# Two transformer blocks on one core: all gate products of the second block in split parts

## The edit

The gate steps of slabs 0 and 1 become exact products as well, so all eight half slabs of the gates are split. Three of them (slab 0 and the first half of slab 1) are split in the stage of the shift tiles: high parts by ScalarE after its work of q = 5, 6, 7, low parts by VectorE in q = 6, 7, 8. The other five are split in the gate stage; the first of these takes the place of the split of the rows, which is gone, since the parts of the rows made for the shift tiles are now kept. Their whole, used by the key columns, is laid elsewhere. Steps of all slabs now go in the order of the exact ones, and ScalarE no longer waits for `gates_half`. The split of the first half of the output slab moves back: on ScalarE behind the last gate rows, on VectorE from before `h_full` to before `bonus_full`.

```diff
-    m.n1_hi = over("n1_hi", area_at, after_lat + 5 * PAIRS * T, KD, T)
+    m.n1_hi = over("n1_hi", hT_at, 0, KD, T)
+    m.n1 = view(KD, T, at=after_lat + 3 * PAIRS * T)
-    m.gate_hi = over("gate_hi", extra_at, 0, SLAB // 2)
+    m.gate_hi = (over("gate_hi0", area_at, 16384, SLAB // 2), over("gate_hi1", area_at, after_lat + 5 * PAIRS * T, SLAB // 2),
+                 over("gate_hi2", extra_at, 0, SLAB // 2))
...
-EXACT_GATES = 2
+EARLY_GATES = 3
 def gate_step(i):
     j, r = i // (2 * KD), i % (2 * KD)
-    if j < EXACT_GATES:
-        return j, r // KD, r % KD
     return j, r // 4 % 2, r // KD * 4 + r % 4
...
 def gate_half(m, j, h):
     slot, half = PLAN2[W_GATES + j].slot, slice(h * (SLAB // 2), (h + 1) * (SLAB // 2))
-    room = m.ring_lo[:, PLAN2[W_GATES + 1].slot]
-    hi = m.gate_hi[:, :] if (j, h) in ((2, 0), (3, 1)) else room[:, 0:SLAB // 2] if j == 2 else room[:, SLAB // 2:]
+    n = 2 * j + h
+    if n < EARLY_GATES:
+        hi = m.gate_hi[n][:, :]
+    elif n == 5:
+        hi = m.gate_hi[2][:, :]
+    else:
+        freed, part = ((0, 0), (0, 1), None, (1, 0), (1, 1))[n - EARLY_GATES]
+        hi = m.ring_lo[:, PLAN2[W_GATES + freed].slot, part * (SLAB // 2):(part + 1) * (SLAB // 2)]
     return hi, m.ring_lo[:, slot, half], m.ring[:, slot, half]
...
-            if j < EXACT_GATES:
-                if k == 0 and t == 0:
-                    landed(W_GATES + j)
-                w = slab(m, PLAN2[W_GATES + j].slot, KD, BANK)
-                ins = mm(out, m.hT[:, k, tokens], w[:, k, :], start=k == 0, stop=k == KD - 1)
-            else:
-                if k % 4 == 0 and t == 0:
-                    wait("gate_lo", 2 * (j - EXACT_GATES) + k // 4 + 2)
-                rows = [a.rearrange("p (k n) -> p k n", n=T)[:, k, tokens] for a in gate_rows_split(m)[:2]]
-                w = [a.rearrange("p (k n) -> p k n", n=BANK)[:, k % 4, :] for a in gate_half(m, j, k // 4)[:2]]
-                first, ins = exact(m, out, rows, w, k == 0, k == KD - 1)
+            half = 2 * j + k // 4
+            if k % 4 == 0 and t == 0:
+                if half < EARLY_GATES:
+                    wait("early_gate_lo", half + 1)
+                else:
+                    wait("gate_lo", half - EARLY_GATES + 1)
+            w = [a.rearrange("p (k n) -> p k n", n=BANK)[:, k % 4, :] for a in gate_half(m, j, k // 4)[:2]]
+            first, ins = exact(m, out, [a[:, k, tokens] for a in (m.n1_hi, m.n1_lo)], w, k == 0, k == KD - 1)
...
@@ scalar_second, in the loop over q
+        if 5 <= q < 8:
+            n = q - 5
+            landed2(m, act, l, W_GATES + n // 2)
+            high(m, *gate_half(m, n // 2, n % 2)).then_inc(s("early_gate_hi"), 1)
...
@@ scalar_rwkv
-    wait("n1_whole")
-    high(m, *gate_rows_split(m)).then_inc(s("gate_hi"), 1)
+    high(m, *gate_half(m, 1, 1)).then_inc(s("gate_hi"), 1)
...
-    wait("gates_half")
     high(m, *gate_half(m, 3, 1)).then_inc(s("gate_hi"), 1)
...
-    split_first_out()
     gate_rows("rest")
+    split_first_out()
...
@@ vector_second, in the loop over q
+        if 6 <= q < 9:
+            dve.wait_ge(*at("early_gate_hi", l, q - 5))
+            low(m, *gate_half(m, (q - 6) // 2, q % 2)).then_inc(s("early_gate_lo"), 1)
...
@@ vector_rwkv
-    low(m, *gate_rows_split(m)).then_inc(s("gate_lo"), 1)
+    low(m, *gate_half(m, 1, 1)).then_inc(s("gate_lo"), 1)
...
-    vector_split2(m, dve, l, H_OUT2)
     wait("h_full")
...
@@ vector_mla
+    vector_split2(m, dve, l, H_OUT2)
     dve.wait_ge(*at("bonus_full", l))
```

More of the change, by code:

```diff
@@ L380 @@
              ("state_set", 2 * (NCH - 2)), ("y_full", 2), ("y_cols", 2), ("gates_full", 2 * PAIRS), ("gates_sig", 2 * PAIRS),
-             ("gate_hi", 5), ("gate_lo", 5), ("gates_half", 1)):
+             ("early_gate_hi", 3), ("early_gate_lo", 3), ("gate_hi", 5), ("gate_lo", 5)):
     group(n, second=[(n, c)])
@@ L2902, in tensor_second @@
         for k in range(KD):
-            ins = mm(ps[:, 3 + t, QL:LAT], m.hT[:, k, tokens], keys[:, k, :], start=k == 0, stop=k == KD - 1)
+            ins = mm(ps[:, 3 + t, QL:LAT], m.n1[:, k, tokens], keys[:, k, :], start=k == 0, stop=k == KD - 1)
             if k == 0:
@@ L3127, in gates_done @@
     return sum(gate_step(i)[2] == KD - 1 for i in range(GATE_FILLS[point][1]))
-def gate_rows_split(m):
-    room = m.ring_lo[:, PLAN2[W_GATES].slot]
-    return room[:, 0:SLAB // 2], room[:, SLAB // 2:], m.hT[:, :, :].rearrange("p k n -> p (k n)")
 def gate_half(m, j, h):
     slot, half = PLAN2[W_GATES + j].slot, slice(h * (SLAB // 2), (h + 1) * (SLAB // 2))
-    room = m.ring_lo[:, PLAN2[W_GATES + 1].slot]
-    hi = m.gate_hi[:, :] if (j, h) in ((2, 0), (3, 1)) else room[:, 0:SLAB // 2] if j == 2 else room[:, SLAB // 2:]
+    n = 2 * j + h
[6 more added lines that the diff above has]
+        hi = m.ring_lo[:, PLAN2[W_GATES + freed].slot, part * (SLAB // 2):(part + 1) * (SLAB // 2)]
     return hi, m.ring_lo[:, slot, half], m.ring[:, slot, half]
@@ L3163, in fill @@
                     wait("gates_sig", n - 1)
-            if j < EXACT_GATES:
-                if k == 0 and t == 0:
-                    landed(W_GATES + j)
-                w = slab(m, PLAN2[W_GATES + j].slot, KD, BANK)
-                ins = mm(out, m.hT[:, k, tokens], w[:, k, :], start=k == 0, stop=k == KD - 1)
-            else:
-                if k % 4 == 0 and t == 0:
-                    wait("gate_lo", 2 * (j - EXACT_GATES) + k // 4 + 2)
-                rows = [a.rearrange("p (k n) -> p k n", n=T)[:, k, tokens] for a in gate_rows_split(m)[:2]]
-                w = [a.rearrange("p (k n) -> p k n", n=BANK)[:, k % 4, :] for a in gate_half(m, j, k // 4)[:2]]
-                first, ins = exact(m, out, rows, w, k == 0, k == KD - 1)
-                if j == PAIRS - 1 and k == 0 and t == 0:
-                    first.then_inc(used(W_GATES + j - 1), 1)
+            half = 2 * j + k // 4
[6 more added lines that the diff above has]
+            first, ins = exact(m, out, [a[:, k, tokens] for a in (m.n1_hi, m.n1_lo)], w, k == 0, k == KD - 1)
+            if j == PAIRS - 1 and k == 0 and t == 0:
+                first.then_inc(used(W_GATES + j - 1), 1)
             if k == KD - 1:
                 ins.then_inc(s("gates_full"), 1)
-            elif j == EXACT_GATES and t == 1 and k == 3:
-                ins.then_inc(s("gates_half"), 1)
     def turn(b, src, half):
@@ L3856, in scalar_rwkv @@
         go(m.WU[:, 4 * b:4 * b + 4, :], ps[:, b, :].rearrange("p (u n) -> p u n", n=P), ACT.Copy).then_inc(s("wu_a"), 1)
+    gate_rows("rest")
     split_first_out()
-    gate_rows("rest")
 def gpsimd_second(m, pool, l):
@@ L3944, in vector_second @@
     dve.wait_ge(*at("n1_cols_d", l))
-    v.tensor_tensor(m.hT[:, :, :], m.n1_hi[:, :, :], m.n1_lo[:, :, :], ALU.add).then_inc(s("n1_whole"), 1)
+    v.tensor_tensor(m.n1, m.n1_hi[:, :, :], m.n1_lo[:, :, :], ALU.add).then_inc(s("n1_whole"), 1)
     dve.wait_ge(*at("n1_spread", l))
```

## The program it belongs to

```python
def _mixer_block(n, cos, sin, w_in, mu_shift, ...):
    p = n @ w_in
    p_rw = p[..., :SHIFT_COLS]
    p_rw = p_rw + (_token_shift(p_rw) - p_rw) * mu_shift
    p_r, p_k, p_v, p_w, p_a, p_g = jnp.split(p_rw, rw_splits, axis=-1)
    p_mla = p[..., SHIFT_COLS:SHIFT_COLS + MLA_COLS]
    gate_a, gate_b = jnp.split(p[..., SHIFT_COLS + MLA_COLS:], 2, axis=-1)

    y_a = _rwkv7_time_mix(p_r, p_k, p_v, p_w, p_a, p_g, ...) @ w_out_rwkv
    y_b = _mla(q_lat, kv_lat, k_pe, ...) @ w_out_mla
    merged = jax.nn.sigmoid(gate_a) * y_a + jax.nn.sigmoid(gate_b) * y_b
    return merged @ w_out
```

## The kernel as it stood

| | before |
|---|---|
| measured time, median of 3 runs | 2152.17 us (2149.14 to 2154.25) |
| profiled execution, its own time | recorded as its span alone: 2150.6 us |
| PE busy | 1896.7 us (88%) |
| DVE busy | 915.6 us (43%) |
| ACT busy | 705.2 us (33%) |
| plain gate steps (L3168) | 128 matrix products in both layers, 1335.0 to 1809.6 us |
| granted TensorE clock, 1285 to 1475 us | 1.00 |

### One profiled run, no edit

How to read it: one execution, slowest core, us unless ns; L and a number is a source line. 1 busy time by engine, 2 the same in 40 slices (tenths; PEclk the granted TensorE clock), 3 DMA queues, 4 the chain that set the end, 5 groups by cost and what they waited for, 6 DMA issues and landing times.

```text
span 2150.6 us, 37589 instructions
## 1 busy us (share of the span) xinstructions
PE 1896.7 (88%) x16744; PEld 1282.8 (60%) x16744; DVE 915.6 (43%) x1340; ACT 705.2 (33%) x1023; POOL 47.3 (2%) x68
## 2 busy tenths in 40 slices
PE   9999968877768999866766689999999999999998
PEld 7897314332224785312222248677999886779996
DVE  6644201001104754101101137458676574486774
ACT  6644100000003643211111135325544453255443
POOL 2000000000000100000000000000000000000000
PEclk9999989999989999988888899999999999999999
DMA  9266999999999367999999995032853360238540
GB/s 340 98 252 254 420 423 423 425 425 424 428 428 380 120 242 325 427 428 429 428 429 429 429 400 199 4 125 95 265 196 137 123 228 4 92 107 276 185 159 20
DMA packets 142207, 592.53 MB, mean 276 GB/s; under 512 B 5840, under 2 KB 59296, under 8 KB 116720
## 3 DMA queue, kind: packets, MB, share of 16 engines
q1 hardware_dynamic: 140960, 586.68, 68.9%
q0 software_dynamic: 1104, 3.70, 0.5%
HBM read 589.30 MB, written 1.05 MB: 275 GB/s over the span
## 4 chain that ended last, share of the span: by engine, by line
PE 63%; DMA 27%; DVE 4%; ACT 2%; SPq 1%; issue 1%; DVEq 0%; POOL 0%; POOLq 0%; ACTq 0%
PE ps L654 36%; DMA ring<-in_w_up 27%; PE ps L1638 10%; PE ps L3168 3%; PE ps L3217 1%; PE ps L1672 1%; PE ps L1682 1%; PE ps L671 1%; DVE ring_lo L630 1%; PE ps L1567 1%; DMA area<-in_mem 1%; ACT slab_hi L625 1%; PE ps L1211 1%; PE ps L3315 1%; PE ps L3414 0%
## 5 line engine op out<-in xcount | busy, mean ns | idle before, releaser
L1638 PE MATMUL ps<-ring,area 128*32 128x512 f32 x1728 | 275.8, 688 | 154.0 <-DMA ring<-in_w_up 154.0
L630 DVE TENSOR_TENSOR ring_lo<-ring,slab_hi 128x2048 fp32r<-128x2048 f32 (+2 forms) x137 | 302.8, 2213 | 182.4 <-ACT slab_hi L625 182.3
L625 ACT ACTIVATE slab_hi<-ring 128x2048 fp32r<-128x2048 f32 (+2 forms) x137 | 253.3, 1851 | 254.3 <-PE ps L654 237.8
L1638 PEld LDWEIGHTS ps<-ring,area 128*32 128x32 f32 x1728 | 64.8, 124 | 323.5 <-DMA ring<-in_w_up 185.5
L654 PE MATMUL ps<-hT_hi,slab_hi 128*128 128x256 f32 x832 | 234.6, 282 | 0.5 <-DVE ring_lo L630 0.5
L654 PE MATMUL ps<-hT_hi,ring_lo 128*128 128x256 f32 x832 | 233.1, 280 | 0.0
L654 PE MATMUL ps<-hT_lo,slab_hi 128*128 128x256 f32 x832 | 232.9, 280 | 0.0
L2020 ACT ACTIVATE area<-ps 128x512 f32<-128x512 f32 x32 | 19.1, 597 | 548.3 <-PE ps L1638 507.6
L2662 DVE COPY area<-ps 128x256 f32<-128x256 f32 x32 | 13.6, 424 | 411.7 <-PE ps L1543 411.7
L1672 PE MATMUL ps<-ring,area 128*32 128x512 f32 x984 | 122.3, 617 | 55.6 <-DVE area L2693 31.0
L654 PEld LDWEIGHTS ps<-hT_hi,slab_hi 128*128 128x128 f32 x832 | 156.7, 188 | 1.3 <-DVE ring_lo L630 1.1
(11 more groups left out here) (494 smaller groups left out, 3302.7 us busy)
## 6 DMA issues: line engine op xcount, KB each, us to landing
ring<-in_w_down SPq DMA_DIRECT2D x59, 2048.0 KB, 25.5
ring<-in_w_up SPq DMA_DIRECT2D x58, 2048.0 KB, 21.2
ring<-in_w_gate SPq DMA_DIRECT2D x56, 2048.0 KB, 15.7
ring<-in_w_ffn_up SPq DMA_DIRECT2D x44, 1024.0 KB, 8.3
ring<-in_w_in SPq DMA_DIRECT2D x18, 2048.0 KB, 12.8
ring<-in_w_ffn_down SPq DMA_DIRECT2D x10, 2048.0 KB, 8.0
area<-in_w_gate SPq DMA_DIRECT2D x6, 2048.0 KB, 12.9
ring<-in_xattn_w_kv SPq DMA_DIRECT2D x4, 2048.0 KB, 17.1
```

Source lines behind the costliest of these rows:

```text
L625: return m.nc.scalar.activation(hi, whole, ACT.Copy)
L630: return m.nc.vector.tensor_tensor(lo, whole, hi, ALU.subtract)
L1638: ins = mm(ps[32 * g:32 * g + CAP, 1, :], m.tokT[:, k, :], rows[:, (g % 2) * BANK:(g % 2 + 1) * BANK], start=k == 0, stop=k == KD - 1)
```

## Timing with the edit

The kernel needs nearly the same time, 0.17% more.

| | before | changed |
|---|---|---|
| median of 20 runs each | 2152.28 us (2147.95 to 2156.47) | 2156.56 us (2151.3 to 2161.58) |
| ratio, with its 95% interval | | 1.0017 (1.0011 to 1.0023) |
| profiled span | 2150.6 us | 2154.6 us |
| PE, DVE, ACT busy | 1896.7, 915.6, 705.2 us | 1891.4, 928.8, 716.3 us |

What follows compares the result with a forecast made beforehand. The prediction took TensorE to set the pace in the gate stage. Shorter steps save 2.98 us and later VectorE inputs cost 1.51, so 1.5 us a layer, 3 us for two: 2149.2 us, range 2145 to 2154.

Steps and rivals of the forecast that it cites:

- 19 shorter steps behind the first chunk product: Gate stage, TensorE: 19 steps a layer each save 0.157 us, 2.98 us a layer, kept because the waits between have room.
- VectorE's later inputs: Ahead of the first chunk product: added low parts and a wait for ScalarE make VectorE's pair inputs 1.5 us later.
- the 13 steps ahead of the first chunk product: TensorE, before the first chunk product: their gain of about 2 us a layer becomes a wait for VectorE's pair inputs.
- three idle pieces of VectorE: VectorE's idle 1.26, 0.97 and 3.97 us before its reciprocal take up 6.20 of the added low parts' 6.87 us.
- the 0.84 us that it added for ScalarE's scaling: VectorE's last shift pair, before its reciprocal, now waits its whole 0.84 us for ScalarE's scaling.
- The output half slab's split: The first output half's low part moves into an idle gap of VectorE, at no cost.
- The way named for a slower kernel: None of VectorE's idle time before its reciprocal can be used: 7.8 us more, 2160 us; chance of slower 0.08.

## Review

### Why the prediction was wrong

The forecast was 2149.2 us, 3 us faster, from 2.98 us a layer saved by 19 shorter steps behind the first chunk product, less 1.5 us a layer for VectorE's later inputs. The kernel took 2156.56 us, 0.17% more than before (0.11 to 0.23%).

**The main cause: in the gate stage TensorE is bound by the supply of its instructions, so shorter fills save nothing there.** Its work there is groups of small products of the recurrence (the first is a chunk product, most of the others are block products), with the gate steps as fills between them. The step that failed is "the 19 steps keep their gain, the waits in between having room": the recurrence waits for masks and copies of VectorE and ScalarE, and these did have room, since behind the first chunk product none of TensorE's waits over 0.15 us in the changed kernel is for them; but the limit was another. With the shorter steps but without VectorE's added low parts the kernel took 0.05% more than before (-0.04 to 0.13%), not the 0.28% less that the steps were to bring. The stretch from the first chunk product on took 63.6 us in the first layer, at full clock throughout, and 66.9 in the second, where it took 63.6 and 66.1 before. TensorE's idle time for which the profile names no releaser was 3.2 and 5.2 us there, for 0.9 and 3.3 before, and each product group that such a wait cuts in two is itself about 0.2 us longer; in the first layer the two together, some 2.2 and 0.7 us more than before, make up the 2.98 us. In the second the clock fell once, at a cost of at most an estimated 0.5 us. Where half of the block products' instructions were left out, this idle time all but vanished, with plain steps and with shorter ones, and the shorter steps gained 3.0 us (the clock's fall taken off) and 2.7 us in the two layers. And in the kernel before, more instructions alone, at the same work and nearly the same product time, cost 3.0 us (0.14%).

The sizes fit. A block product is 128 products and 128 weight loads in the trace, 256 instructions in 1.22 us. Three plain steps are 6 products with 6 loads in 2.77 us, three exact ones 9 with 9 in 2.28. Instructions come in at about 256 per 3.7 us in this stage, so 268 of them need an estimated 3.9 us and 274 need 4.0. Block product and plain fill take 3.99 us, just enough; with the exact fill they take 3.50, and the half microsecond saved is spent waiting. The kernel before was already at this limit: a transfer of instructions every 3.7 us in the middle, and 4.2 us of such waits.

All 58 pieces of this idle time over 0.2 us, in the gate stages of the eight traces, end at a TensorE row whose number leaves the same remainder, 37, on division by 256; the waits for VectorE end at other ones. Each of the 58 ends 1.2 to 1.6 us after the end of a transfer of 16,384 bytes on the queue named "instruction", and the next transfer starts 1.1 to 1.7 us after the piece has ended. The Trainium skill states, in "Runtime: NRT & Kernel Launch" under "Instruction fetch mechanics", that an engine's instructions are refilled in blocks of 16 KiB, 256 instructions, by a DMA queue of the sequencer's own: the trace agrees (packets of 16,384 bytes, and the 256). It also says that the cost of crossing such a block is mostly hidden: here it is not, with 4.2 us of waits before and 8.3 us after, and the measurement decides.

**The low clock, which the prediction did not have.** It counted the gain of the 13 steps ahead of the first chunk product as a wait that costs nothing. That wait grew to 2.87 and 2.85 us, with VectorE late besides, and behind it the granted clock fell from 1.00 to 0.50 (1.2 of 2.4 GHz): the first fill of three took 3.84 and 4.14 us for 2.28. By itself this is 3.4 us in two layers. But instructions come in during the slow fill too: with TensorE kept busy through the wait the clock stayed up right behind it, and waits for instructions of 0.7, 1.3 and 2.5 us came instead. Behind these the clock fell after all, for 3.4 us in each layer, and in the first a fill of three took 3.84 us again. That kernel took 0.11% more than before, against 0.17%, with intervals that overlap. The low clock was mostly moved there and not taken away (6.8 us of it in the two layers, for 10.2 us), so how much of the loss is its own stays open.

**VectorE's later inputs: right in kind, a little large.** Forecast was 1.5 us a layer; the pair inputs came 1.2 us later and the first chunk product 0.9 us. Of the three idle pieces of VectorE that the prediction filled, that of 0.97 us stayed (0.98 us), which the 0.84 us that it added for ScalarE's scaling about made up for. With the added splits and plain steps the kernel took 0.06% more than before (-0.02 to 0.15%), 1.3 us in both layers, which is not clear of zero.

**Right:** the gain of the 13 steps ahead of the first chunk product became a wait there. The output half slab's split moved at no cost: from the last of the recurrence to the attention's scores the distance between the two kernels stays at 1.98 us in the first layer and 3.9 in the second.

**The sum of the parts**, both layers: 1.9 us for the later chunk product, 3.4 for the first fills at the low clock and 0.5 for the chunk products beside them, 4.1 more of waiting for instructions, less 5.96 for the shorter steps, which makes 3.9 us. The timed difference is 3.7 us. The two traces differ by 5.3 us in these stretches; of the 1.4 us left over, 0.9 lie behind the stretch in the first layer, 0.36 of it again waiting without a releaser. The rest is not settled; the 0.2 us by which a product group grows that a wait cuts in two are not in this sum. Apart, the shorter steps came to 0.05% and the added splits to 0.06%; what the 0.17% of both together has beyond that lies within the intervals.

The way named for a slower kernel, that none of VectorE's idle time could be used, did not happen: VectorE's waits of 1.26 and 3.97 us were filled.

### What to carry to other kernels

Where a profile shows idle time for which nothing is named ("issue"), number all of the engine's rows: if the pieces end at the same place in blocks of 256, as here, the engine is likely waiting for its instructions. The long, plain products among bursts of small ones then give the supply time, and making them shorter, with more instructions, gained nothing here. Price a shorter filler by what limits the stretch, instructions too, and not by its own time. And a new wait of some microseconds on TensorE is not free even where something else sets the pace: the clock may fall behind it.

### What the hardware showed that was not expected

- TensorE took about 256 instructions per 3.7 us (transfers mostly 3.3 to 4.6 us apart in the stretch), while a block product uses up 256 in 1.22 us. Its waits for them ended 1.2 to 1.6 us after the end of a transfer.
- Behind idle times of 2.87 and 2.85 us the clock fell to 0.50; behind 1.84 and 1.83 us it stayed up in both layers of one kernel, and fell in one of two layers in another. It also fell behind waits for instructions of 2.46 and 1.49 us, while another of 1.49 us, in the changed kernel, left it at 1.00.
- Half of a block product, 64 of its products of 32 by 32, on two of four positions, took 1.13 us; all 128, on four, took 1.22.
- One plain float32 step of 128 by 512 is two products and two loads in the trace, 0.86 us in a long fill; three products of split parts take 0.70 us.
